# Stage seams of a two-layer decoder trunk: first weights split before the barrier, last tile turned after it, two warm-ups left out

### What does this kernel compute?

```python
def reference(x, p, ...):
    for i in range(DEPTH):                      # DEPTH = 2
        y = gdn_mixer(x, ...) if i % 2 == 0 else fox_mixer(x, ...)
        x = layer_norm(DN_ALPHA * x + y, ln_g[i], ln_b[i])
        gate = jax.nn.sigmoid(x @ ple_w_gate[i])
        x = x + gate * (p[i] @ ple_w_proj[i])
    return x

def fox_mixer(x, w_in, b_f, q_norm_g, k_norm_g, w_out):
    h = x @ w_in
    q, k, v, z, f_raw = jnp.split(h, ...)
    q, k = rms_norm(q, q_norm_g), rms_norm(k, k_norm_g)   # by head
    c = jnp.cumsum(jax.nn.log_sigmoid(f_raw + b_f), axis=1)
    o = forgetting_attention(q, k, v, c)        # logits + c[t] - c[s], causal softmax
    return (o * jax.nn.silu(z)) @ w_out
```

### What does the change do?

Two shared tiles, `weights` (a high and a low one), take the place of the split-weight tiles of four stages, so that they outlive a barrier. The last normalisations of `mixer_out` now also split the two row blocks of the next `ple_w_proj` (ScalarE and GpSimd) and then start the loads of the first `ple_w_gate` rows. The end of the first `gated_embedding` splits the first two rows of the value weights, turns tile 6 in the middle of the last gate products, no longer turns tile 7 and no longer waits for its stores to land; `fox_values` waits for the stores before it overwrites `x1`. `fox_values` turns and splits tile 7 at its start, in place of the warm-up, and splits the first column block of attention's weights in its last product; attention starts without a warm-up and without that split. Within `fox_values` the logarithms of the forget gate are cut into pieces and spread over four products.

```diff
 def mixer_out(...):
     @block.sync
+            sp.wait_ge(lead_low, 2)
+            more.start(sp)
...
     @block.scalar
                 step(act.activation(r, r, ACT.Exp, scale=-0.5), rstd_made)
+                if t in (3, 4):
+                    if t == 3:
+                        lead.arrive(act)
+                    step(act.activation(lead_hi[:, t - 3], ring[:, t - 3], ACT.Copy), lead_high)
...
     @block.gpsimd
+                if i in (4, 5):
+                    pool.wait_ge(lead_high, i - 3)
+                    step(pool.tensor_tensor(lead_lo[:, i - 4], ring[:, i - 4], lead_hi[:, i - 4].bitcast(F32),
+                                            ALU.subtract), lead_low)
...
 def gated_embedding(...):
     @block.sync
-            sp.wait_ge(stored, 16 * NT)
+            if last:
+                sp.wait_ge(stored, 16 * NT)
...
     @block.tensor
             flip_both("x1", 0)
             flip_both("x1", 1)
-            pe.wait_ge(w_low, 2 * KP)
             project(0)
...
                 if ends:
                     for k in range(KT):
                         gates(t, k, (1,))
-            flip_both("x2", NT - 2)
-            flip_both("x2", NT - 1)
+                        if k == 4:
+                            flip_both("x2", NT - 2)
...
     @block.scalar
-            for k in range(KP):
-                high_weights(k)
             high_p(0)
             high_parts("x1", 0)
...
             sigmoid(NT - 1, 0)
+            if not last:
+                high_rows()
             high_parts("x2", NT - 2)
             sigmoid(NT - 1, 1)
-            high_parts("x2", NT - 1)
...
 def fox_values(...):
     @block.tensor
+                    if m == 0 and t >= NT - 2:
+                        pe.wait_ge(tile_low, t - NT + 3)
...
-            warm_up(pe, c, bank[NT - 1])
+            for half in range(2):
+                for j in range(4):
+                    mm = pe.transpose(bank[NT - 2 + half][:, j * P:(j + 1) * P],
+                                      values[:, NT - 1, (4 * half + j) * P:(4 * half + j + 1) * P], c["ident"][:])
+                mm.then_inc(tile_flipped, 1)
...
-                    if h == 0 and i == M4:
+                    if h == 0 and i == M3:
                         gate_sums()
-                    if h == 0 and i == M3:
+                    if h == 1 and i == M1:
                         gate_rows()
...
     @block.scalar
+            def lead_columns():
+
+                after[0].arrive(act)
+                act.wait_ge(made, 2 * (2 * PRODUCTS - 1))
+                step(act.activation(lead_hi[:, 0], column_blocks(ring)[:, 0], ACT.Copy), lead_high)
+
             def take_values(n):
+                if n == 0:
+                    act.wait_ge(x2_stored, 16 * NT)
...
-            for m in range(ROUNDS):
+            for half in range(2):
+                act.wait_ge(tile_flipped, half + 1)
+                step(act.activation(tile_part(half)[0], tile_bank(half), ACT.Copy), tile_high)
+            for m in range(LEAD_ROWS, ROUNDS):
...
     @block.vector
+                    if h == 0 and i == M5:
+                        gate_logs()
                     if i == M5:
                         last_mix(h)
+                    if h == 0 and i == M5:
+                        gate_log_begins()
+                    if h == 0 and i == M7:
+                        series_of_log(dve, step, sums[:, 0], logs)
+                    if h == 0 and i == M4:
+                        gate_log_ends()
+                    if h == PANELS - 1 and i == M3:
+                        dve.wait_ge(lead_high, 1)
+                        step(dve.tensor_tensor(lead_lo[:, 0], column_blocks(ring)[:, 0], lead_hi[:, 0].bitcast(F32),
+                                               ALU.subtract), lead_low)
                     if i >= M5:
                         add(h, i)
-                    if h == 0 and i == M5:
-                        gate_logs()
-                    if h == 0 and i == M6:
-                        gate_log_ends()
-                    if h == 0 and i == M4:
+                    if h == 0 and i == M3:
                         gate_totals()
...
 def fox_attention(...):
     @block.tensor
-            warm_up(pe, c, scores[0])
             pe.wait_ge(ready, 1)
...
     @block.scalar
-            high_part(0)
             act.wait_ge(ready, 1)
...
     @block.vector
-            dve.wait_ge(w_high, 1)
-            step(dve.tensor_tensor(w_lo[:, 0], w_raw[:, 0], w_hi[:, 0].bitcast(F32), ALU.subtract), w_low)
             dve.wait_ge(small, 64)
```

More of the change, by code:

```diff
@@ L123, in warm_up, with by_columns, by_rows @@
         pe.matmul(bank[:, 0:P], c["ident"][:], c["tri"][:], start=True, stop=True)
+def by_columns(weights):
+    return weights[:].rearrange("p (b s) (k n) -> p b (s k) n", b=2, n=P)
+def by_rows(weights):
+    return weights[:].rearrange("p (k s) n -> p k (s n)", k=2)
 def right_halves(ap, level):
@@ L183 @@
 AT_G_ROWS = 40
+LEAD_ROWS = 2
 PARTS = 8
@@ L190, with delta_net @@
 OUT_ROWS = tuple(range(10, 26, 2))
-def delta_net(nc, c, ring, turned_input, after, xh, xl, gates, w_in, gate_bias, a_log_dram, conv_w, norm_g, g_rows_dram, qkvz_space, o_t,
+def delta_net(nc, c, ring, turned_input, after, xh, xl, gates, w_in, gate_bias, a_log_dram, conv_w, norm_g, g_rows_dram, weights, qkvz_space, o_t,
               w_out, residual):
@@ L197, in delta_net @@
         w_raw = column_blocks(ring)
-        w_hi = sb("w_hi", [P, 2, KT, P], F32R)
-        w_lo = sb("w_lo", [P, 2, KT, P], F32R)
+        w_hi, w_lo = (by_columns(w) for w in weights)
         raw = sb("raw", [P, 2, T + P])
@@ L978, in _, with mixer_out @@
                         convolve(it, u, part)
-def mixer_out(nc, c, ring, ahead, after, o, parts, residual, w_out, ln_g, ln_b, w_hi, w_lo, x1, final, name):
+def mixer_out(nc, c, ring, ahead, after, o, parts, residual, w_out, ln_g, ln_b, w_hi, w_lo, x1, final, weights, lead, more, name):
     with Phase(nc, name) as ph:
@@ L1002, in mixer_out @@
         eps_made, half_made = sem("eps_made"), sem("half_made")
+        lead_high, lead_low = sem("lead_high"), sem("lead_low")
+        lead_hi, lead_lo = (by_rows(w) for w in weights)
         block = ph.enter_context(nc.Block())
@@ L1182, in _, with gated_embedding @@
                 step(pool.tensor_tensor(x1[:, turns[i]], mixed[:, i % 2], shift[:], ALU.add), x_made)
-def gated_embedding(nc, c, ring, ahead, after, x1, p_turned, w_gate, w_proj, out_dram, xh, xl, stored, final, ln_g, ln_b, spare, name):
+                if i in (4, 5):
+                    pool.wait_ge(lead_high, i - 3)
+                    step(pool.tensor_tensor(lead_lo[:, i - 4], ring[:, i - 4], lead_hi[:, i - 4].bitcast(F32),
+                                            ALU.subtract), lead_low)
+def gated_embedding(nc, c, ring, ahead, after, x1, p_turned, w_gate, w_proj, out_dram, xh, xl, stored, final, ln_g, ln_b, spare, weights, more, name):
     KP = p_turned.shape[0] // P
@@ L1192, in gated_embedding @@
         w_raw = half_rows(ring)
-        w_hi, w_lo = sb("w_hi", [P, KW, D], F32R), sb("w_lo", [P, KW, D], F32R)
+        w_hi, w_lo = sb("w_hi", [P, KT, D], F32R), sb("w_lo", [P, KT, D], F32R)
+        lead_hi, lead_lo = (by_rows(w) for w in weights)
+        row_hi, row_lo = weights
         p_hi, p_lo = sb("p_hi", [P, KP, P], F32R), sb("p_lo", [P, KP, P], F32R)
@@ L1225, in gated_embedding @@
         if not last:
-            pieces += two("x2", NT - 2) + two("x2", NT - 1)
+            pieces += two("x2", NT - 2)
         order = {piece: n for n, piece in enumerate(pieces)}
@@ L1256, in _ @@
             load_p(1)
-            for n in range(RAW, 2 * KW):
+            for n in range(FIRST + RAW, 2 * KW):
                 load_w(n)
@@ L1294, in multiply @@
                     cols = slice(half * HALF, (half + 1) * HALF)
-                    pe.matmul(out[:, cols], hi, w_hi[:, k, cols], start=first, stop=False)
-                    pe.matmul(out[:, cols], hi, w_lo[:, k, cols], start=False, stop=False)
-                    mm = pe.matmul(out[:, cols], lo, w_hi[:, k, cols], start=False, stop=end)
+                    own_hi, own_lo = part(k, cols)
+                    pe.matmul(out[:, cols], hi, own_hi, start=first, stop=False)
+                    pe.matmul(out[:, cols], hi, own_lo, start=False, stop=False)
+                    mm = pe.matmul(out[:, cols], lo, own_hi, start=False, stop=end)
                 return mm
@@ L1387, in high_weights, with high_rows @@
                 for n in (2 * k, 2 * k + 1):
-                    if n < RAW:
-                        ahead.arrive(act)
-                    else:
-                        act.wait_ge(w_loaded[n % RAW], 16 * (n // RAW))
-                    cols = slice(n % 2 * HALF, (n % 2 + 1) * HALF)
-                    step(act.activation(w_hi[:, k, cols], w_raw[:, n % RAW], ACT.Copy), w_high)
-            for k in range(KP):
-                high_weights(k)
+                    if n < FIRST + RAW:
```

(72 more changed lines are left out.)

56 lines of the change are left out of this document (33 added, 23 removed).

### What does the profiler show before the change?

How to read it: one execution, slowest core, us unless ns; L and a number is a source line. 1 busy time by engine, 2 the same in 40 slices (tenths; PEclk the granted TensorE clock), 3 DMA queues, 4 the chain that set the end, 5 groups by cost and what they waited for, 6 DMA issues and landing times. The chain is left out here.

```text
span 1750.3 us, 28796 instructions
## 1 busy us (share of the span) xinstructions
PE 1676.7 (96%) x11109; PEld 1277.7 (73%) x11109; DVE 945.1 (54%) x1715; ACT 808.1 (46%) x1302; POOL 312.3 (18%) x243
## 2 busy tenths in 40 slices
PE   9999999999999899889989999999999999899898
PEld 6777777777777767678878777666666665687786
DVE  5757667575766634854374261344444454577533
ACT  4746466464555732152223332656555565531411
POOL 5213212121222251300000001222221221013000
PEclk9999999999999999999999999999999999999999
DMA  6212021210201121051122023111111101041411
GB/s 159 62 26 50 13 50 19 55 37 26 50 13 40 59 97 61 25 168 46 40 68 67 13 60 74 40 43 34 43 45 32 45 20 43 11 171 37 144 46 51
DMA packets 118584, 95.47 MB, mean 55 GB/s; under 512 B 19697, under 2 KB 102833, under 8 KB 118449
## 3 DMA queue, kind: packets, MB, share of 16 engines
q1 hardware_dynamic: 118448, 93.64, 18.9%
HBM read 85.13 MB, written 8.49 MB: 53 GB/s over the span
## 5 line engine op out<-in xcount | busy, mean ns | idle before, releaser
L435 PE MATMUL gdn_unit<-part_hi,gdn_w_hi 128*128 128x512 f32 x496 | 225.4, 455 | 0.0
L437 PE MATMUL gdn_unit<-part_hi,gdn_w_lo 128*128 128x512 f32 x496 | 195.2, 394 | 0.0
L436 PE MATMUL gdn_unit<-part_lo,gdn_w_hi 128*128 128x512 f32 x496 | 194.1, 391 | 0.0
L2387 DVE CUSTOM_DVE_ANT_0 fa_probs<-fa_scores,fa_decay 128x896 f32<-128x896 f32 (+7 forms) x128 | 97.0, 758 | 121.2 <-PE fa_scores L2199 73.6
L867 DVE SCALAR_TENSOR_TENSOR x<-gdn_raw,gdn_taps,x 128x512 f32<-128x512 f32 x144 | 129.3, 898 | 25.1 <-ACT x L665 20.3
L399 POOL TENSOR_TENSOR gdn_w_lo<-ring,gdn_w_hi 128x1024 fp32r<-128x1024 f32 x31 | 75.1, 2423 | 251.2 <-ACT gdn_w_hi L645 251.2
L2333 ACT ACTIVATE fa_probs_t<-fa_turned 128x512 f32<-128x512 f32 (+1 forms) x96 | 52.4, 546 | 138.8 <-PE fa_turned L2216 138.2
L2327 ACT ACTIVATE fa_probs<-fa_probs,fa_top 128x896 f32<-128x896 f32 (+7 forms) x128 | 99.4, 777 | 22.2 <-DVE fa_top L2387 18.4
L437 PEld LDWEIGHTS gdn_unit<-part_hi,gdn_w_lo 128*128 128x128 f32 x496 | 93.1, 188 | 20.9
L435 PEld LDWEIGHTS gdn_unit<-part_hi,gdn_w_hi 128*128 128x128 f32 x496 | 93.7, 189 | 15.8 <-issue 3.6
L1295 PE MATMUL e_gate<-e_w_hi,part_hi 128*128 128x512 f32 x256 | 101.9, 398 | 3.2 <-DVE part_lo L1430 2.8
(11 more groups left out here) (356 smaller groups left out, 3734.0 us busy)
## 6 DMA issues: line engine op xcount, KB each, us to landing
ring<-in_gdn_w_in_dram SPq DMA_DIRECT2D x31, 512.0 KB, 4.5
ring<-in_fox_w_in_dram SPq DMA_DIRECT2D x20, 512.0 KB, 4.7
ring<-in_ple_w_gate_dram SPq DMA_DIRECT2D x32, 256.0 KB, 3.0
fa_decay<-c_rows_scratch SPq DMA_DIRECT2D x64, 128.0 KB, 3.0
gdn_g_bc<-g_rows_scratch SPq DMA_DIRECT2D x8, 512.0 KB, 8.6
ring<-in_fox_w_in_dram SPq DMA_DIRECT2D x16, 256.0 KB, 2.8
x_scratch<-x SPq DMA_DIRECT2D x8, 512.0 KB, 2.9
m_old<-x_scratch SPq DMA_DIRECT2D x8, 512.0 KB, 3.5
```

Source lines behind the costliest of these rows:

```text
L435: pe.matmul(out, w_hi[:, j % 2, k, :], xh[:, k, ts], start=(k == 0), stop=False)
L436: pe.matmul(out, w_hi[:, j % 2, k, :], xl[:, k, ts], start=False, stop=False)
L437: mm = pe.matmul(out, w_lo[:, j % 2, k, :], xh[:, k, ts], start=False, stop=(k == KT - 1))
L2387: step(dve.tensor_tensor_reduce(probs[:, n % 3, blocks(e)], scores[head][:, blocks(e)], decay[:, head, blocks(e)], 1.0, 3e38, ALU.add, ALU ...
```

### How long did it take before?

| | before |
|---|---|
| time, median of 3 runs | 1751.94 us (1751.91 to 1753.74) |
| profiled execution, its time | 1751.99 us |
| profiled execution, its span | 1750.3 us |
| TensorE products busy | 1676.7 us, 96% |
| TensorE weight loads busy | 1277.7 us, 73% |
| VectorE busy | 945.1 us, 54% |
| ScalarE busy | 808.1 us, 46% |
| GpSimd busy | 312.3 us, 18% |
| mean granted TensorE clock | 0.99 |

### What happened to the run time?

Run time went down by 0.71%.

The changed kernel took 1740.47 us (median of 4, 1738.38 to 1740.63) against 1752.12 us (median of 4, 1751.91 to 1753.74) for the kernel before: a ratio of 0.9929, 95% interval 0.9912 to 0.9946. The span of the profiled execution fell from 1750.3 to 1738.8 us; TensorE was busy for 1673.5 us of it, 96% as before.

The account below looks back on a forecast made before the run. The prediction took TensorE, busy 96% of the span, to bound the kernel, with the gain at barriers between stages. Its terms of 4.3, 1.7, 1.8 and 2.5 us sum to 10.3, so 1741.6 us, range 1738.0 to 1746.0.

Parts of the forecast that it names:

- First seam: From the embedding's last gate product to the first value product: starts 5.3 us earlier, 1 us lost again, net 4.3.
- 1 us of low clock: At the value stage's start, products run through about 2 us of TensorE's reduced clock and lose half.
- Second seam: From the value stage to attention: first product moves from 1072.17 to about 1068.6, 3.5 us gross, net 1.7.
- the charge of 1.8 us for the low clock: At attention's start, TensorE's reduced clock was to take back 1.8 us of the 3.5 us gained.
- Starts of the two embeddings: The projection's 3.1 us wait for the split of p shrinks, bounded by p's load: 0.9 us each, 1.8 together.
- Logarithms: In the value stage, TensorE's 3.5 us of waits for adds behind VectorE's long chain fall to 1: 2.5 gained.
- The four terms: Gains at embedding to values 4.3 us, values to attention 1.7, embedding starts 1.8 and gate logarithms 2.5; sum 10.3.
- The strongest way to a slower kernel: Without warm-ups, reduced clock lasts about 20 us entering values and attention, taking 19 from gross 13: 1757 us; slower, chance 0.03.

### Why was the prediction right?

The forecast of 1741.6 us, and most of its reason, held: 1740.47 us measured. The main cause of the 11.7 us (14.6 us in a later session) is that work which stood between the last product of one stage and the first of the next was moved ahead of the barrier or out of its way. The way from the embedding's last gate product to the first value product fell from 12.25 to 5.57 us and that from the value stage to attention from 6.73 to 3.17 us; with the first seam put back as before the time lost 3.7 to 6.0 us, with attention's start put back 2.1 to 4.4 us. The third part is the forget gate's logarithms: cut into pieces they make the value stage 3.8 us shorter, and back in one piece they cost 3.3 to 5.6 us. These losses come from ratios whose intervals add some 3 us either way.

- **First seam, forecast 4.3 us net.** The start of the first value product was forecast 5.3 us sooner, less 1 us of low clock. The way shrank by 6.7 us, of which 0.8 are turns moved in front of the last gate products, a price that the forecast left out: 5.9 us gross. The low clock behind the first value product lasted between 1.4 and 4.5 us in the five profiled executions with this seam as changed. Measured up to a product 22 us into the value stage, 3.8 to 5.3 us are left net, 4.6 in the mean. That the barrier was held by the stores as well as by the last tile's split was right: with the wait for the stores alone put back the stage opens 3.65 us after the add in place of 1.36, and 2.3 us of the way are gone again.
- **Second seam, forecast 1.7 us net.** The 3.5 us gross were right (3.56, and the way is 3.17 us in all six executions that start attention so). The step that was off is the charge of 1.8 us for the low clock: in three of six profiled executions it did not come at all, and in three it lasted 3.0 to 3.4 us behind the first product and cost 1.4 to 1.6 us. The charge was about right for half of the executions; net are 2.2 to 3.9 us, 3.1 in the mean.
- **Starts of the two embeddings, forecast 1.8 us.** This term failed, and the step that failed is the sentence that the splits moved ahead of the barriers fall on engines with slack and cost nothing. What they were to bring was right: with the split of the projection's weights ahead, the projection starts 3.30 us behind the first turn and not 4.13, so 0.83 us sooner at each start, against 0.9 forecast, with the load of p as the next bound. (In two of seven executions that load came late at the second start, and the projection waited 1.2 and 2.0 us for it.) But the first turn itself comes later: 6.7 us behind the last mixer product at the first start and not 5.8, and 4.1 and not 3.8 at the second. So at most 0.5 us of the 1.8 are left, and with those splits put back behind the barrier no loss shows in the time (ratio 0.9922, between 0.9929 and 0.9916 of the changed kernel). At the first start the cause is shown: GpSimd's subtraction of 2.4 us runs beside the normalisation on VectorE, and one of its operations goes from 0.82 to 1.70 us, on the chain that the barrier waits for. It takes 1.68 to 1.70 us in all seven executions with the split ahead, and 0.81 to 0.82 us in the three without. What holds the barrier 0.3 us longer at the second start isn't shown. Timeline of the kernel before, then of the changed kernel:

```profile
739.01 0.82 DVE L1169 TENSOR_SCALAR m_mixed<-m_mixed,m_moments,m_rstd 128x1024 f32<-128x1024 f32 x1 [0.73 <-ACT m_rstd L1118]
```

```profile
739.49 2.40 POOL L1212 TENSOR_TENSOR weights_lo<-ring,weights_hi 128x1024 fp32r<-128x1024 f32 x1
...
740.74 1.70 DVE L1196 TENSOR_SCALAR m_mixed<-m_mixed,m_moments,m_rstd 128x1024 f32<-128x1024 f32 x1 [0.73 <-ACT m_rstd L1141]
...
741.75 0.39 PE L1077 MATMUL m_y<-part_hi,m_o_lo 128*128 128x512 f32 x1
...
748.48 1.94 PE L1323 MATMUL e_flip<-ident,x 128*128 128x128 f32 x8 [6.34 <-PEq L49]
...
751.78 0.78 PE L1335 MATMUL e_proj<-weights_hi,e_p_hi 128*128 128x512 f32 x1
```

  The Trainium skill ("GPSIMD Engine Reference", "Specifications") says that GpSimd shares its SBUF interfaces with VectorE and names VectorE instructions in a 2-port mode or with two SBUF inputs as those that contend with it. The trace agrees in that this operation is longer only beside GpSimd's; in which mode it ran no row shows.
- **Logarithms, forecast 2.5 us.** Mechanism right, size too low: the waits fell from 3.5 to 0.3 us, not to 1, and behind its 97th product the value stage takes 154.3 to 154.4 us in seven executions with the pieces, against 158.2 before: 3.8 us.
- **What made the sum come out near.** The four terms as measured add up to about 12 us, against 10.3 forecast: the logarithms and the second seam were 1.3 and 1.4 us too small, the first seam 0.3, and the embeddings' starts 1.3 too large, so part of the nearness is luck. Scatter that the change doesn't touch comes on top: the way to the first mixer output took 685.8 us in one execution of the changed kernel and 683.4 in another, 1.4 us of it through one stretch of low clock.
- **The strongest way to a slower kernel**, 20 us of low clock at both seams (1757 us; its own figures, 13 us gained and 19 lost, give 1758), did not come: the longest low clock behind a first product at these seams, in the changed kernel and its variants, was 4.5 us. Leaving the warm-ups out was no cause by itself: the kernel before without them took the same time (ratio 1.0002, 0.9993 to 1.0011). They became worth removing only with the first weights ready ahead of the barrier; put back into the changed kernel they lengthen the two ways by 6.2 us, of which 2.5 to 5.5 us are left some 22 us into the stages, and the time by 1.2 to 3.5 us, which is not clear of noise.

### What carries over to other kernels?

At a seam between stages, list what stands from the last product to the first, and move ahead of the barrier all that needs nothing from the stage that ends: loads, splits, turns, and waits for stores that only a later stage must see. In this kernel a warm-up beside such work cost nothing, so taking it out alone brought nothing; once the work was gone it lay on the path. Before moving a split to an idle engine look at what the other engines do at that moment: a helper that runs beside the last chain in front of a barrier can give back what it saves, as here 0.9 us lost in front of the barrier for 0.8 gained behind it.

### What did the runs show of the hardware?

- A standstill of TensorE of 2.78 us in front of attention, the same in six executions, was followed by no low clock in three of them, and in the others by 3.4 us at 1.2 GHz; in two of those the fall came when the first products had already run for some 0.6 us at full speed. The Trainium skill ("TensorE: Matmul & The Clock Gate", "What's actually happening") says that the array is throttled by default and activity releases it. The trace agrees in that each of these stretches ends while products run; it shows besides that the fall can lag into busy work.
- The same instructions ahead of the first mixer output took 683.4 and 685.8 us in two executions of one kernel; 1.4 us of this arose in a stretch of low clock at 640 to 644 us that only one of them has. Differences under 2 us in one execution's time say little here; the ways between two products do.
- From the end of the last busy instruction to the first of the next stage the barrier took 1.36 us at the first seam of the changed kernel, with the issue of a store inside it, and 1.0 to 1.1 us at the same and the next seam and the embedding starts of the kernel before.
- A VectorE TENSOR_SCALAR of 128x1024 float32 took 0.81 to 0.82 us with GpSimd idle and 1.68 to 1.70 us beside a GpSimd subtraction of 2.4 us.
